# Activation sums without the shift, another order of the second modulation's sums and loads, and the last pair's sums one group later, in a layer of a diffusion backbone

## The chip, the cores and the metric

The kernel runs on one core of one Trainium2 chip. The metric is the time of one execution on the device in microseconds (us). The engines of the core are TensorE (PE, matrix products; PEld are its weight loads), VectorE (DVE), ScalarE (ACT), GpSimd (POOL) and SyncE (SP), whose queue starts the transfers between the chip's memory (HBM) and the core's (SBUF).

## The reference

A latent stream of 512 tokens of 2048 channels goes through one layer: a token mixer, and then the MLP that this change is about.

```python
h = modulate(rms_norm(x, norm2_gain[layer]), sh2, sc2)
x = x + g2[:, None, :] * squared_relu_mlp(h, w_ff1[layer], w_ff2[layer])
...
def modulate(h, shift, scale):
    return h * (1 + scale[:, None, :]) + shift[:, None, :]
...
def squared_relu_mlp(h, w1, w2):
    return jnp.square(jax.nn.relu(h @ w1)) @ w2
```

`w_ff1` is 2048 x 8192 and `w_ff2` 8192 x 2048, all in float32. The modulation's shift `sh2`, scale and gate `g2` are columns of `silu(c) @ w_ada + b_ada`, a matrix of 2048 x 12288 that is read for one row of `c`.

## The kernel before

Every float32 product is made of three: an operand is split into a high part (rounded to fp32r, the format in which TensorE works fast) and a low part (what is left), and hi x hi, lo x hi and hi x lo are added in the same PSUM bank. The high part is a copy by ScalarE, the low part a subtraction by VectorE or GpSimd. So each weight block (`raw`, 128 x 1024, 512 KB) that SP loads passes ScalarE (`w_hi`), then VectorE (`w_lo`), then TensorE.

Each engine's program is written out by hand in order, with semaphores between them. An engine that waits holds up all that is written behind the wait.

The normed, scaled activations lie in `x_t`, 128 channels x 512 tokens for each of 16 blocks `kt`. The shift (`mod2[:, 1]`) is added by ScalarE when it writes `h_hi` and by VectorE when it writes `h_lo`. The first product begins with two pairs of column blocks done plainly: "first units" (six weight blocks that are loaded ahead, of which 4 and 5 are split into `third_hi` and `third_lo`, since these lie over a part of `x_res`, the residual, which has to be copied out to HBM as `x_kept` before; the semaphore of that copy is `x_stored`), which go through `kt` in order, and then the second pair.

After that come 15 groups (g = 0 to 14) of two pairs each, by a scheme of seven products in the manner of Strassen: the weights are quartered (B11, B12, B21, B22) and the activations too (low or high half of the channels, EARLY or LATE tokens), and the products are of sums of quarters. A group has 14 units, and its weight sums `t1` to `t4` are made by VectorE in place in `raw` (`sum_t1` to `sum_t4`). The activations' sums are made once, ahead of group 0 (`comb_raw`, S1 to S4, 128 x 2048 each), from `x_t`, to which ScalarE adds the shift (`add_bias`, sixteen instructions), and are rounded by `comb_round` and `comb_low`.

The squared outputs (`hid`) are the activations of the second product, whose groups are numbered on, 15 to 30. It needs sums too: for each pair VectorE makes them (`half_sums`, four instructions), ScalarE rounds them (`half_split`), VectorE takes the low parts (`half_low`), and SP stores the whole to HBM (`store_pair`, 1792 KB). There is one buffer, so ScalarE's `half_square` of the next pair waits for the landing of the store (`hid_stored`), and the `w_hi` behind it on ScalarE wait too. Pair 2g is handled early in group g, and pair 2g+1 late.

In groups 1 to 12 the gate of the MLP is worked out on the side, 64 parts of `w_ada` (256 KB each): SP loads part q (`load_ada3`) into one of two slots, VectorE multiplies and adds it (`ada3_step`, of which a group has five, numbered 0 to 4).

## Time and profile before

| what | us |
|---|---|
| median of three runs | 2527.88 |
| the runs | 2524.41 to 2530.48 |
| the profiled execution, its own time | 2518.72 |
| its span in the trace | 2516.9 |

The profiled execution is one of its own, and its trace is where the durations below are from. In it TensorE is busy 2411.5 us (96% of the span), VectorE 1891.1 (75%), ScalarE 1005.4 (40%), GpSimd 368.3 (15%). An engine's busy time says little by itself here; where TensorE waits, and for which engine, is read from the rows further below. A duration of a matrix product in the trace is longer than the step from one to the next, since they overlap.

### The profile page before, as it was taken

How to read it: one execution, taken by the hardware profiler on the slowest of the kernel's cores; microseconds unless marked ns; L12 is line 12 of the kernel's file. 1: busy time of each engine (PE TensorE's matmuls, PEld its weight loads, DVE VectorE, ACT ScalarE, POOL GpSimd, SP SyncE). 2: the span in 40 equal slices, each digit the busy share in tenths (PEclk: the TensorE clock that was granted, in tenths of full speed). 3: DMA queues.
4: the chain of work that ended last, by engine and by line, in shares of the span. 5: the costliest groups of instructions: out<-in, count | busy, mean ns of one | idle time of the engine just before them, and what ended most of it. 6: DMA issues, size and time to landing. Idle time of an engine off the chain costs nothing.

```text
span 2516.9 us, 36905 instructions
## 1 busy us (share of the span) xinstructions
PE 2411.5 (96%) x14008; PEld 2094.7 (83%) x14008; DVE 1891.1 (75%) x2143; ACT 1005.4 (40%) x1243; POOL 368.3 (15%) x154
## 2 busy tenths in 40 slices
PE   5999999999999999999899999999998999999997
PEld 3689888888888887787799999999987888888885
DVE  4356557777777535667889898989878889889988
ACT  4244322222322223225555555555553333343433
POOL 0100243333333443343100000000000000000000
PEclk9999999999999999999999999999999999999998
DMA  9945543333333652465365656565669888998883
GB/s 363 365 126 166 189 162 118 105 104 108 101 108 117 209 192 92 160 209 189 129 243 197 247 190 249 185 247 189 233 248 326 301 318 288 369 340 282 320 304 128
DMA packets 186344, 536.06 MB, mean 213 GB/s; under 512 B 15600, under 2 KB 15856, under 8 KB 179056
## 3 DMA queue, kind: packets, MB, share of 16 engines
q1 hardware_dynamic: 185792, 533.89, 60.0%
q8 instruction: 80, 1.31, 0.2%
q10 hardware_dynamic: 432, 0.54, 0.1%
q14 instruction: 40, 0.33, 0.0%
HBM read 467.26 MB, written 67.12 MB: 212 GB/s over the span
## 4 chain that ended last, share of the span: by engine, by line
PE 39%; issue 27%; DVE 13%; POOL 9%; DMA 8%; ACT 2%; SPq 1%; POOLq 0%; DVEq 0%; ACTq 0%
POOL w_lo L549 9%; PE banks L2192 6%; PE banks L2193 6%; PE banks L2194 6%; DVE w_lo L1460 5%; DMA raw<-in_w_stream 4%; PE banks L2156 2%; PE banks L2158 2%; PE banks L2157 2%; DMA ada_w<-in_w_ada 2%; PE banks L1773 2%; PE banks L1775 2%; PE banks L1774 2%; DVE raw L1467 1%; DVE half L1421 1%
## 5 line engine op out<-in xcount | busy, mean ns | idle before, releaser
L868 ACT ACTIVATE w_hi<-raw 128x1024 fp32r<-128x1024 f32 x434 | 451.9, 1057 | 423.1 <-PE banks L2194 226.7
L1460 DVE TENSOR_TENSOR w_lo<-raw,w_hi 128x1024 fp32r<-128x1024 f32 x434 | 523.6, 1219 | 82.6 <-ACT w_hi L868 82.6
L583 ACT ACTIVATE w_hi<-raw 128x1024 fp32r<-128x1024 f32 x186 | 197.4, 1061 | 736.4 <-PE banks L1761 487.7
L549 POOL TENSOR_TENSOR w_lo<-raw,w_hi 128x1024 fp32r<-128x1024 f32 x144 | 353.3, 2454 | 819.8 <-ACT w_hi L583 819.8
L2192 PE MATMUL banks<-w_hi,hid 128*128 128x512 f32 x896 | 351.5, 392 | 13.1 <-DVE w_lo L1460 6.2
L2193 PE MATMUL banks<-w_lo,hid 128*128 128x512 f32 x896 | 350.3, 391 | 0.0
L2194 PE MATMUL banks<-w_hi,hid 128*128 128x512 f32 x896 | 350.3, 391 | 0.0
L1759 PE MATMUL banks<-h_hi,w_hi 128*128 128x512 f32 x720 | 289.1, 402 | 0.0
L2156 PE MATMUL banks<-h_hi,w_hi 128*128 128x256 f32 x960 | 274.5, 286 | 12.4 <-DVE w_lo L1460 6.8
L1761 PE MATMUL banks<-h_hi,w_lo 128*128 128x512 f32 x720 | 281.0, 390 | 0.0
L1760 PE MATMUL banks<-h_lo,w_hi 128*128 128x512 f32 x720 | 280.6, 390 | 0.0
L1128 DVE SCALAR_TENSOR_TENSOR ada_acc<-ada_w,cs,ada_acc 128x512 f32<-128x512 f32 x180 | 213.1, 1184 | 83.2 <-DMA ada_w<-in_w_ada 76.6
L2157 PE MATMUL banks<-h_lo,w_hi 128*128 128x256 f32 x960 | 273.3, 285 | 0.0
L2158 PE MATMUL banks<-h_hi,w_lo 128*128 128x256 f32 x960 | 273.2, 285 | 0.0
L2156 PE MATMUL banks<-comb,w_hi 128*128 128x256 f32 x720 | 206.1, 286 | 9.8 <-DVE w_lo L1460 7.0
L2192 PEld LDWEIGHTS banks<-w_hi,hid 128*128 128x128 f32 x896 | 169.2, 189 | 52.7 <-DVE w_lo L1460 7.7
L2157 PE MATMUL banks<-comb,w_hi 128*128 128x256 f32 x720 | 203.7, 283 | 0.0
L2158 PE MATMUL banks<-comb,w_lo 128*128 128x256 f32 x720 | 203.6, 283 | 0.0
L2194 PEld LDWEIGHTS banks<-w_hi,hid 128*128 128x128 f32 x896 | 169.2, 189 | 35.7
L2193 PEld LDWEIGHTS banks<-w_lo,hid 128*128 128x128 f32 x896 | 169.1, 189 | 34.6
L2156 PEld LDWEIGHTS banks<-h_hi,w_hi 128*128 128x128 f32 x960 | 186.0, 194 | 14.4 <-DVE w_lo L1460 8.0
L2158 PEld LDWEIGHTS banks<-h_hi,w_lo 128*128 128x128 f32 x960 | 186.0, 194 | 0.0
(277 smaller groups left out, 4470.8 us busy)
## 6 DMA issues: line engine op xcount, KB each, us to landing
raw<-in_w_stream SPq DMA_DIRECT2D x440, 512.0 KB, 4.8
hid<-hid_kept SPq DMA_DIRECT2D x112, 1024.0 KB, 7.1
ada_w<-in_w_ada SPq DMA_DIRECT2D x160, 512.0 KB, 5.0
hid_kept<-half SPq DMA_DIRECT2D x32, 1792.0 KB, 6.8
ada_w<-in_w_ada SPq DMA_DIRECT2D x64, 256.0 KB, 6.5
x_tok<-in_x SPq DMA_DIRECT2D x4, 1024.0 KB, 9.1
x_res<-in_x SPq DMA_DIRECT2D x4, 1024.0 KB, 8.0
x_kept<-x_res SPq DMA_DIRECT2D x4, 1024.0 KB, 9.7
```

The lines of the kernel that those rows point to most:

```text
L549: pool.tensor_tensor(w_lo[:, r % 2], raw[:, r], w_hi[:, r % 2].bitcast(F32), ALU.subtract).then_inc(lo_done, 1)
L868: act.activation(operand_w(par, i)[0], raw_of(o), ACT.Copy).then_inc(hi_done, 1)
L1460: dve.tensor_tensor(lo, raw_of(OPERAND[i // 2] + i % 2), hi.bitcast(F32), ALU.subtract).then_inc(lo2_done, 1)
L1759: pe.matmul(dst, wh, hi[:, kt], start=(kt == 0), stop=False)
L1760: pe.matmul(dst, wh, lo[:, kt], start=False, stop=False)
L1761: mm = pe.matmul(dst, wl, hi[:, kt], start=False, stop=(kt == KT - 1))
L2156: pe.matmul(dst, wh[:, cols_k], xh, start=(p in (0, 1, 3) and k == 0), stop=False, skip_group_check=True)
L2157: pe.matmul(dst, wh[:, cols_k], xl, start=False, stop=False, skip_group_check=True)
L2158: mm = pe.matmul(dst, wl[:, cols_k], xh, start=False, stop=(k == 7), skip_group_check=True)
L2192: pe.matmul(dst, xh, wh[:, ws_], start=start, stop=False, skip_group_check=True)
L2193: pe.matmul(dst, xh, wl[:, ws_], start=False, stop=False, skip_group_check=True)
L2194: mm = pe.matmul(dst, xl, wh[:, ws_], start=False, stop=(h == 1 and k == 1), skip_group_check=True)
```

## The change

It has three parts.

The activations' sums are formed from `x_t` without the shift. S3 and S4 are differences in which it cancels; S2 and S1 still need a shift, S2 that of the high channels and S1 the sum of both, a new tile `comb_bias`. It is added while they are rounded, in eight pieces of 128 x 256 on ScalarE and eight on VectorE each, in place of one instruction of 128 x 2048. The sixteen `add_bias` are gone. The order of VectorE's and ScalarE's work ahead of group 0 and in it changes, and `third_hi` of units 4 and 5 stands behind the blocks 11 and 13 of `h_hi`, where it stood behind all sixteen.

Steps 1 and 2 of the modulation's sums move ahead in the group, step 3 too by one `w_lo`; of SP's loads for them q+3 and q+4 go out earlier, and the store of pair 2g+1 follows B11's loads.

In group 14 SP issues the store and B21's loads ahead of the first load of `hid`, and the three next ones behind B22's. The sums of the last pair, 31, with their rounding and store, go from group 15 into group 16.

```diff
@@ -462,36 +463,35 @@
 
                 q = 16 * ((g - 1) // 3) + (0, 6, 11)[(g - 1) % 3]
                 if g == 1:
-                    sp.wait_ge(comb_ready, 4)
+                    sp.wait_ge(comb_ready, 24)
                     load_ada3(0)
                     load_ada3(1)
                 if g:
                     store_pair(2 * g)
                     load_ada3(q + 2)
+                    load_ada3(q + 3)
                 next_operand(g, B12)
                 next_operand(g, B12 + 1)
                 if g:
-                    load_ada3(q + 3)
+                    load_ada3(q + 4)
                 next_operand(g, B11)
                 next_operand(g, B11 + 1)
+                store_pair(2 * g + 1)
+                next_operand(g, B21)
+                next_operand(g, B21 + 1)
                 if g == F1_GROUPS - 1:
                     sp.wait_ge(hid_stored, 16 * 4)
                     sp.wait_ge(unit_used, 14 * g + U_RING + 6)
                     load_hid(0, 0)
-                    load_hid(0, 1)
-                if g:
-                    load_ada3(q + 4)
-                store_pair(2 * g + 1)
-                next_operand(g, B21)
-                next_operand(g, B21 + 1)
-                if g == F1_GROUPS - 1:
-                    sp.wait_ge(unit_used, 14 * g + U_RING + 8)
-                    load_hid(0, 2)
-                    load_hid(0, 3)
                 if g:
                     load_ada3(q + 5)
                 next_operand(g, B22)
                 next_operand(g, B22 + 1)
+                if g == F1_GROUPS - 1:
+                    load_hid(0, 1)
+                    sp.wait_ge(unit_used, 14 * g + U_RING + 8)
+                    load_hid(0, 2)
+                    load_hid(0, 3)
                 if g:
                     load_ada3(q + 6)
...
@@ -512,21 +512,20 @@
                 sp.wait_ge(unit_used, 14 * g + (U_RING + 2 * p + 2))
                 load_hid(b, p)
 
-            def group_loads(g, b, after_f1=False):
-
-                if after_f1:
-                    store_pair(PAIRS - 2)
+            def group_loads(g, b):
+
                 for p, o in enumerate((None, B12, B11, B21, B22, None, None)):
                     next_hid(g, b, p)
                     if o is not None:
                         next_operand(g, o)
                         next_operand(g, o + 1)
-                    if p == 2 and after_f1:
-                        store_pair(PAIRS - 1)
-
-            group_loads(F1_GROUPS, 1, True)
+
+            store_pair(PAIRS - 2)
+            group_loads(F1_GROUPS, 1)
+            store_pair(PAIRS - 1)
+            group_loads(F1_GROUPS + 1, 2)
             sp.wait_ge(hid_stored, 16 * PAIRS)
-            with sp.Fori(1, BLOCKS - 1) as g:
+            with sp.Fori(2, BLOCKS - 1) as g:
                 group_loads(g + F1_GROUPS, g + 1)
             sp.wait_ge(g2_stored, 16)
...
@@ -827,22 +826,12 @@
             act.activation(stat[:, 6:10], stat[:, 6:10], ACT.Sqrt, bias=stat[:, 63:64], scale=1.0 / D).then_inc(root, 1)
             keep_turned(3)
 
-            def add_bias(kt):
-
-                act.wait_ge(prep_lo, kt + 1)
-                act.activation(x_t[:, kt], x_t[:, kt], ACT.Identity, bias=mod2[:, 1, kt:kt + 1]).then_inc(biased, 1)
-
             for kt in range(KT):
                 act.wait_ge(scaled, kt + 1)
                 act.activation(h_hi[:, kt], x_t[:, kt], ACT.Identity, bias=mod2[:, 1, kt:kt + 1]).then_inc(prep_hi, 1)
-                if kt in (2, 3):
-                    first_hi_unit(kt)
-                if kt >= 2:
-                    add_bias(kt - 2)
-            first_hi_unit(4)
-            first_hi_unit(5)
-            add_bias(KT - 2)
-            add_bias(KT - 1)
+                if kt in (2, 3, 11, 13):
+                    first_hi_unit({2: 2, 3: 3, 11: 4, 13: 5}[kt])
+            act.wait_ge(prep_lo, KT)
 
             def relu(i, w, used, first=False):
...
                 act.wait_ge(comb_made, made)
-                act.activation(dst, src, ACT.Copy).then_inc(comb_hi, 1)
+                act.activation(dst, src, ACT.Copy).then_inc(comb_hi, 8)
+
+            def comb_round_biased(dst, src, bias):
+
+                for k in range(KT // 2):
+                    act.activation(dst[:, k], src[:, k], ACT.Identity, bias=bias[:, k:k + 1]).then_inc(comb_hi, 1)
 
             def keep_part(g, n, dst, src):
 
...
@@ -932,17 +926,18 @@
             hi_next(U_MLP, 1, 0)
             half_split(0)
             hi_next(U_MLP, 1, 1)
-            comb_round(0, comb_r[:, 1, 0], comb_raw[1], 1)
-            relu(2, 2, U_MLP + 6)
-            comb_round(1, comb_r[:, 0, 0], comb_raw[0], 3)
+            comb_round(0, comb_r[:, 1, 0], comb_raw[1], 3)
             act.wait_ge(comb_made, 4)
             operand_hi(0, 0, 0)
             operand_hi(0, 0, 1)
+            comb_round_biased(comb_r[:, 0, 0], comb_raw[0], mod2[:, 1, KT // 2:KT])
+            relu(2, 2, U_MLP + 6)
             comb_round(2, comb_r[:, 2, 0], comb_raw[2], 4)
+            operand_hi(0, 0, 2)
             relu(3, 3, U_MLP + 8)
-            comb_round(3, h_hi[:, 0:KT // 2, LATE], comb_s1[:], 4)
-            operand_hi(0, 0, 2)
             operand_hi(0, 0, 3)
+            act.wait_ge(comb_bias_made, 1)
+            comb_round_biased(h_hi[:, 0:KT // 2, LATE], comb_s1[:], comb_bias[:])
             half_split(1)
             act.wait_ge(hid_made, 4)
             for i in range(4, 14):
...
@@ -1518,25 +1515,27 @@
                 half_low(2 * g if g else 1)
                 sum_t4(g, 0)
                 operand_low(g, par, 5)
+                if g == 0:
+                    comb_low_biased(24, h_lo[:, lo_rows, LATE], comb_s1[:], h_hi[:, lo_rows, LATE], comb_bias[:])
+                ada3_step(g, 1)
                 sum_t4(g, 1)
                 sum_t1(g, 0)
                 operand_low(g, par, 6)
                 operand_low(g, par, 7)
                 sum_t1(g, 1)
                 join(g, 0, part[2], f1_chain(par, "y"))
+                ada3_step(g, 2)
                 operand_low(g, par, 8)
                 if g:
                     half_sums(2 * g + 1)
-                    ada3_step(g, 1)
                 else:
-                    comb_low(2, comb_r[:, 2, 1], comb_raw[2], comb_r[:, 2, 0])
+                    comb_low(24, comb_r[:, 2, 1], comb_raw[2], comb_r[:, 2, 0])
                 operand_low(g, par, 9)
-                ada3_step(g, 2)
                 operand_low(g, par, 10)
                 if g:
                     half_low(2 * g + 1)
+                ada3_step(g, 3)
                 operand_low(g, par, 11)
-                ada3_step(g, 3)
                 operand_low(g, par, 12)
                 operand_low(g, par, 13)
                 join(g, 1, part[0], f1_chain(par, "x"))
...
@@ -1656,46 +1651,50 @@
 
                 dve.tensor_tensor(dst, a, b, op).then_inc(comb_made, 1)
 
-            def comb_low(n, dst, src, hi):
-
-                dve.wait_ge(comb_hi, n + 1)
-                dve.tensor_tensor(dst, src, hi.bitcast(F32), ALU.subtract).then_inc(comb_ready, 1)
-
+            def comb_low(made, dst, src, hi):
+
+                dve.wait_ge(comb_hi, made)
+                dve.tensor_tensor(dst, src, hi.bitcast(F32), ALU.subtract).then_inc(comb_ready, 8)
+
+            def comb_low_biased(made, dst, src, hi, bias):
+
...
+                    dve.scalar_tensor_tensor(dst[:, k], src[:, k], bias[:, k:k + 1], hi[:, k].bitcast(F32), ALU.add, ALU.subtract).then_inc(comb_ready, 1)
+
+            dve.tensor_tensor(comb_bias[:], mod2[:, 1, lo_rows], mod2[:, 1, hi_rows], ALU.add).then_inc(comb_bias_made, 1)
+            comb_sum(comb_s1[:], x_t[:, lo_rows, LATE], x_t[:, hi_rows, LATE], ALU.add)
+            dve.wait_ge(comb_made, 1)
+            comb_sum(comb_raw[0], comb_s1[:], x_t[:, lo_rows, EARLY], ALU.subtract)
+            dve.wait_ge(x_stored, 16 * TT)
+            comb_sum(comb_raw[1], x_t[:, lo_rows, EARLY], x_t[:, lo_rows, LATE], ALU.subtract)
             square(0, 0, 0)
             square(1, 1, 0)
             half_sums(0)
-            dve.wait_ge(biased, 8)
-            dve.wait_ge(x_stored, 16 * TT)
-            comb_sum(comb_raw[1], x_t[:, lo_rows, EARLY], x_t[:, lo_rows, LATE], ALU.subtract)
-            half_low(0)
-            dve.wait_ge(biased, 16)
-            comb_sum(comb_s1[:], x_t[:, lo_rows, LATE], x_t[:, hi_rows, LATE], ALU.add)
-            dve.wait_ge(comb_made, 2)
-            comb_sum(comb_raw[0], comb_s1[:], x_t[:, lo_rows, EARLY], ALU.subtract)
             dve.wait_ge(comb_made, 3)
             dve.wait_ge(unit_used, U_MLP + 6)
             comb_sum(comb_raw[2], x_t[:, hi_rows, EARLY], comb_raw[0], ALU.subtract)
+            half_low(0)
             operand_low(0, 0, 0)
             operand_low(0, 0, 1)
-            comb_low(0, comb_r[:, 1, 1], comb_raw[1], comb_r[:, 1, 0])
+            comb_low(8, comb_r[:, 1, 1], comb_raw[1], comb_r[:, 1, 0])
+            comb_low_biased(8, comb_r[:, 0, 1], comb_raw[0], comb_r[:, 0, 0], mod2[:, 1, hi_rows])
             square(2, 0, 1)
-            comb_low(1, comb_r[:, 0, 1], comb_raw[0], comb_r[:, 0, 0])
             sum_t3(0, 0)
             sum_t2(0, 0)
+            operand_low(0, 0, 2)
             sum_t3(0, 1)
             square(3, 1, 1)
-            operand_low(0, 0, 2)
-            comb_low(3, h_lo[:, lo_rows, LATE], comb_s1[:], h_hi[:, lo_rows, LATE])
             for g in range(F1_GROUPS):
                 f1_dve(g, g % 2)
-            group_dve(F1_GROUPS, 1, 0, True, True, True)
-            group_dve(F1_GROUPS + 1, 0, 0)
+            group_dve(F1_GROUPS, 1, 0, True, True, PAIRS - 2)
+            group_dve(F1_GROUPS + 1, 0, 0, late=PAIRS - 1)
             with dve.Fori(1, 4) as k:
                 for i in range(2):
```

The order of the rows on the engines follows. First ScalarE, from the fifteenth of the sixteen blocks to the work behind them, before the change (a bracket names the semaphores that an instruction waits for; `mod_64` is `mod2`):

```order
L837 ACTIVATE h_hi<-x_t,mod_64 128x512 [waits scaled]
L833 ACTIVATE x_t<-x_t,mod_64 128x512 [waits prep_lo]
L837 ACTIVATE h_hi<-x_t,mod_64 128x512 [waits scaled]
L833 ACTIVATE x_t<-x_t,mod_64 128x512 [waits prep_lo]
L790 ACTIVATE third_hi<-raw 128x1024 [waits x_stored,raw_landed0]
L790 ACTIVATE third_hi<-raw 128x1024 [waits x_stored,raw_landed1]
L833 ACTIVATE x_t<-x_t,mod_64 128x512 [waits prep_lo] x2
L852 ACTIVATE relu_sb<-banks 128x512 [waits unit_used] x2
L583 ACTIVATE w_hi<-raw 128x1024 [waits raw_landed2,unit_used]
```

And after it, from the fifth block on:

```order
L831 ACTIVATE h_hi<-x_t,mod_64 128x512 [waits scaled] x8
L789 ACTIVATE third_hi<-raw 128x1024 [waits x_stored,raw_landed0]
L831 ACTIVATE h_hi<-x_t,mod_64 128x512 [waits scaled] x2
L789 ACTIVATE third_hi<-raw 128x1024 [waits x_stored,raw_landed1]
L831 ACTIVATE h_hi<-x_t,mod_64 128x512 [waits scaled] x2
L841 ACTIVATE relu_sb<-banks 128x512 [waits unit_used,prep_lo]
L841 ACTIVATE relu_sb<-banks 128x512 [waits unit_used]
L582 ACTIVATE w_hi<-raw 128x1024 [waits raw_landed2,unit_used]
```

The two `third_hi` with their wait for `x_stored` now stand ahead of four and of two of the `h_hi`, and the instructions at L833, `add_bias`, are gone.

Second VectorE in one of the groups 1 to 12, from the join ahead of the eighth `w_lo` (`part`) to the twelfth, before (L1411 to L1416 are `half_sums`, L1421 `half_low`, `ada_acc` the modulation's sums, `half` the half that is stored):

```order
L1454 TENSOR_TENSOR part_114<-banks,part_114 128x512
L1460 TENSOR_TENSOR w_lo<-raw,w_hi 128x1024
L1411 TENSOR_TENSOR half<-half 128x256
L1412 TENSOR_TENSOR half<-half 128x256
L1414 TENSOR_TENSOR half<-half 128x256
L1416 TENSOR_TENSOR half<-half 128x256
L1443 SCALAR_TENSOR_TENSOR ada_acc_128<-ada_w_127,cs,ada_acc_128 128x512
L1460 TENSOR_TENSOR w_lo<-raw,w_hi 128x1024
L1443 SCALAR_TENSOR_TENSOR ada_acc_128<-ada_w_127,cs,ada_acc_128 128x512
L1460 TENSOR_TENSOR w_lo<-raw_129,w_hi 128x1024
L1421 TENSOR_TENSOR half<-half 128x7x256
L1460 TENSOR_TENSOR w_lo<-raw_129,w_hi 128x1024
```

And after it, where these lines have the numbers L1408 to L1413 and L1418:

```order
L1451 TENSOR_TENSOR part_115<-banks,part_115 128x512
L1440 SCALAR_TENSOR_TENSOR ada_acc_129<-ada_w_128,cs,ada_acc_129 128x512
L1457 TENSOR_TENSOR w_lo<-raw,w_hi 128x1024
L1408 TENSOR_TENSOR half<-half 128x256
L1409 TENSOR_TENSOR half<-half 128x256
L1411 TENSOR_TENSOR half<-half 128x256
L1413 TENSOR_TENSOR half<-half 128x256
L1457 TENSOR_TENSOR w_lo<-raw,w_hi 128x1024
L1457 TENSOR_TENSOR w_lo<-raw_130,w_hi 128x1024
L1418 TENSOR_TENSOR half<-half 128x7x256
L1440 SCALAR_TENSOR_TENSOR ada_acc_129<-ada_w_128,cs,ada_acc_129 128x512
L1457 TENSOR_TENSOR w_lo<-raw_130,w_hi 128x1024
```

Between the four sums and `half_low` there are now two `w_lo` and no `ada_acc`; one `ada_acc` stands ahead of the eighth `w_lo`, and one more, not in these rows, further up behind the fifth.

Third SP's queue at the end of the first product, from B12's loads of group 14 on, before (`in_w_stream` are the weights, L416 the store, L421 a load of `hid` of 1 MB):

```order
L440 DMA raw_129<-in_w_stream 128x1024 x2
L440 DMA raw<-in_w_stream 128x1024 x2
L421 DMA hid<-hid_kept 128x4x512 x2
L416 DMA hid_kept<-half 128x3584
L440 DMA raw_129<-in_w_stream 128x1024 x2
L421 DMA hid<-hid_kept 128x4x512 x2
L440 DMA raw<-in_w_stream 128x1024 x2
L421 DMA hid<-hid_kept 128x4x512 x3
```

And after it (L441, L417 and L422 are the same three):

```order
L441 DMA raw_130<-in_w_stream 128x1024 x2
L441 DMA raw<-in_w_stream 128x1024 x2
L417 DMA hid_kept<-half 128x3584
L441 DMA raw_130<-in_w_stream 128x1024 x2
L422 DMA hid<-hid_kept 128x4x512
L441 DMA raw<-in_w_stream 128x1024 x2
L422 DMA hid<-hid_kept 128x4x512 x6
```

The store and the two loads of B21 stand ahead of the first `hid` now, one `hid` ahead of B22's loads where there were four, and the rest behind them.

## Rows read from the trace of the kernel before

**Rows 1.** waits of TensorE, 1276-1868 us: total, times, longest:

```profile
PE banks L2156 <- DVE mod L1135: 5.6, 4, 1.8
PE banks L2156 <- DVE w_lo L1460: 5.4, 16, 0.5
PE banks L2156 <- ACT part L883: 2.7, 4, 0.8
```

**Rows 2.** timeline of ACT, 1192 to 1206 us: start, us, engine, line:

```profile
1193.05 0.72 ACT L837 ACTIVATE h_hi<-x_t,mod 128x512 fp32r<-128x512 f32 x1
...
1200.35 2.01 ACT L790 ACTIVATE third_hi<-raw 128x1024 fp32r<-128x1024 f32 x2 [0.68 <-DMA x_kept<-x_res]
```

**Rows 3.** timeline of SP's queue, 1180 to 1190 us:

```profile
1185.60 3.52 SPq L452 DMA_DIRECT2D x_kept<-x_res  x4
```

**Rows 4.** timeline of POOL, 1172 to 1212 us:

```profile
1179.92 5.28 POOL L563 TENSOR_TENSOR w_lo<-raw,w_hi 128x1024 fp32r<-128x1024 f32 x2 [12.83 <-ACT w_hi L790]
1201.49 4.72 POOL L563 TENSOR_TENSOR third_lo<-raw,third_hi 128x1024 fp32r<-128x1024 f32 x2 [16.29 <-ACT third_hi L790]
```

**Rows 5.** timeline of DVE, 1177 to 1186 us:

```profile
1178.06 0.75 DVE L1392 SCALAR_TENSOR_TENSOR h_lo<-x_t,mod,h_hi 128x512 fp32r<-128x512 f32 x1
...
1181.11 1.83 DVE L1392 SCALAR_TENSOR_TENSOR h_lo<-x_t,mod,h_hi 128x512 fp32r<-128x512 f32 x1 [0.32 <-ACT h_hi L837]
```

**Rows 6.** timeline of PE, 1190 to 1240 us:

```profile
1191.39 0.39 PE L2104 MATMUL banks<-h_hi,w_hi 128*128 128x512 f32 x1
...
1203.91 0.50 PE L1759 MATMUL banks<-h_hi,third_hi 128*128 128x512 f32 x1 [1.48 <-POOL third_lo L563]
...
1238.33 0.58 PE L2156 MATMUL banks<-h_hi,w_hi 128*128 128x256 f32 x1 [5.53 <-DVE w_lo L1460]
```

**Rows 7.** a window: busy of PE, PEld, DVE, ACT, POOL; clock; DMA; GB/s:

```profile
1237.00:1243.00 6.00, 4.67 (x22) 4.67 (x23) 5.97 (x8) 0.00 (x0) 0.00 (x0) 0.50 0.00 0
```

**Rows 8.** timeline of DVE, where group 1 begins:

```profile
1273.53 2.36 DVE L1460 TENSOR_TENSOR w_lo<-raw,w_hi 128x1024 fp32r<-128x1024 f32 x2 [4.11 <-ACT w_hi L868]
```

**Rows 9.** timeline of DVE in group 5:

```profile
1470.54 0.74 DVE L1443 SCALAR_TENSOR_TENSOR ada_acc<-ada_w,cs,ada_acc 128x512 f32<-128x512 f32 x1
...
1474.48 2.02 DVE L1421 TENSOR_TENSOR half<-half 128x1792 fp32r<-128x1792 f32 x1
...
1485.00 2.36 DVE L1460 TENSOR_TENSOR w_lo<-raw,w_hi 128x1024 fp32r<-128x1024 f32 x2 [3.18 <-ACT w_hi L868]
```

**Rows 10.** timeline of DVE in group 13:

```profile
1808.37 1.22 DVE L1460 TENSOR_TENSOR w_lo<-raw,w_hi 128x1024 fp32r<-128x1024 f32 x1
1811.16 1.23 DVE L1460 TENSOR_TENSOR w_lo<-raw,w_hi 128x1024 fp32r<-128x1024 f32 x1 [1.58 <-ACT w_hi L868]
1812.30 2.02 DVE L1421 TENSOR_TENSOR half<-half 128x1792 fp32r<-128x1792 f32 x1
```

**Rows 11.** timeline of DVE: second half_low of groups 1, 12 and 14:

```profile
1303.43 2.02 DVE L1421 TENSOR_TENSOR half<-half 128x1792 fp32r<-128x1792 f32 x1
...
1771.99 2.02 DVE L1421 TENSOR_TENSOR half<-half 128x1792 fp32r<-128x1792 f32 x1
...
1853.00 2.02 DVE L1421 TENSOR_TENSOR half<-half 128x1792 fp32r<-128x1792 f32 x1
```

**Rows 12.** waits of DVE, 1276-1868 us:

```profile
DVE ada_acc L1443 <- DMA ada_w<-in_w_ada: 22.0, 4, 6.0
```

**Rows 13.** timeline of SP's queue at the end of group 14:

```profile
1858.33 7.45 SPq L440 DMA_DIRECT2D raw<-in_w_stream  x1
```

**Rows 14.** timeline of DVE where group 15 begins:

```profile
1867.99 2.36 DVE L1460 TENSOR_TENSOR w_lo<-raw,w_hi 128x1024 fp32r<-128x1024 f32 x2 [8.20 <-ACT w_hi L868]
...
1875.70 1.23 DVE L1467 TENSOR_TENSOR raw<-raw,raw 128x1024 f32<-128x1024 f32 x1 [4.75 <-DMA raw<-in_w_stream]
```

**Rows 15.** waits of TensorE, 1868-1936 us:

```profile
PE banks L2192 <- DVE w_lo L1460: 6.2, 4, 4.4
PE banks L2192 <- DVE y L1497: 4.2, 2, 2.1
```

More of the change, by code:

```diff
@@ L1550, in f1_dve, with group_dve @@
                 sum_t3(g + 1, 1)
-            def group_dve(g, par, n, first=False, after=True, after_f1=False, scaled=None):
+            def group_dve(g, par, n, first=False, after=True, late=None, scaled=None):
                 operand_low(g, par, 3)
-                if after_f1:
-                    half_sums(2 * g)
+                if late is not None:
+                    half_sums(late)
                 sum_t2(g, 1)
                 operand_low(g, par, 4)
-                if after_f1:
-                    half_low(2 * g)
+                if late is not None:
+                    half_low(late)
                 sum_t4(g, 0)
```

21 lines of the change are left out of this document (11 added, 10 removed).

## The prediction

> **What bounds the kernel now.** I read the page first (TensorE is busy nearly all the span), then the waits of TensorE by stretch, then the timelines of the other engines around each wait. In the 15 groups of the first product TensorE waits little: 5.6 us for the second modulation's last sums, 5.4 us in 16 pieces for `w_lo`, 2.7 us for ScalarE's parts [rows 1], 13.7 us over some 590. No edit to those groups can gain more than that. The reader is to see, though, that these short waits are the outside of a loop that sets the groups' period. The second `half_low` of groups 1 and 12 starts at 1303.43 and 1771.99 [rows 11]: 468.56 / 11 = 42.60 us a group. Its links, in group 5 [rows 9]: `half_low` at 1474.48, then the store of that half, its landing, ScalarE's `half_square` and the next `w_hi`, which are queued behind the landing, and VectorE's first `w_lo` of group 6 at 1485.00, 10.52 later, after 3.18 us of idling for that `w_hi`. From there to the next `half_low` VectorE works almost without a gap. What VectorE is given between a group's first `w_lo` and its second `half_low` therefore lengthens the period one for one; what it is given behind `half_low` fills idle time. The two other places with waits are the way into the first product (5.53 us at 1238.33 [rows 6], with 4.67 us of work around it at a granted clock of 0.50, 1.2 of 2.4 GHz [rows 7], worth 2.3 us) and the way out of it (4.4 us for a `w_lo`, twice 2.1 for VectorE's y sums [rows 15]).
>
> The profiled execution took 2518.72 us, 9.2 less than the median 2527.88. I sum against the former and add the difference to the median. Less than 0.2% (5 us) can't be told from no change.
>
> **Part A, the sums without the shift.** Sixteen `add_bias` of ScalarE go. In that stretch ScalarE follows VectorE: `h_hi` comes once in 1.32 us with an `add_bias` between, so removing them shortens nothing there. What counts is the place of `third_hi` 4 and 5. They wait for `x_stored`, the landing of the four `x_kept` copies, issued from 1185.60 to 1189.1 [rows 3]; before, ScalarE came to them after everything else, and had to idle 0.68 us still, until 1200.35 [rows 2]. Now unit 4 stands behind `h_hi` 11. That one started at 1193.05 and takes 0.72 [rows 2], so ScalarE arrives at 1193.8 and stands there 6.6 us, for nothing in the change issues those copies earlier. Queued behind it are `h_hi` 12 to 15, so VectorE's `h_lo` 12, so TensorE's products of token block 12. In the second half of the first units TensorE started at 1191.39 and went through eight blocks, 48 products, until 1203.91 - 1.48 = 1202.43 [rows 6], 0.23 us a product; it wants block 12 after 24 of them, at 1196.9. The conversion takes 1.0 (2.01 for two), `h_hi` 12 another 0.7: 1202.1. Then `h_lo` 12 meets GpSimd's `third_lo`, which follows the conversion as it did at 1201.49, 2.4 us each (4.72 for two) [rows 4]. `h_lo` takes 0.75 alone, and 1.83 at 1181.11, while GpSimd had such an instruction from 1179.92 on [rows 4, 5]; I take that it ends when GpSimd's first one does, 1204.3. (The Trainium skill, "SBUF — State Buffer", section "SBUF: two separate sides", says that VectorE and GpSimd share a port by an exclusive lock held for a whole instruction; the stretched rows agree with it. By that rule the block would come at 1204.3, by the single duration at 1202.9.) So TensorE waits 7.4 us, then has 24 products, 5.5 us, of which about 2.4 are lost again to the lower clock, as in [rows 7]: the second pair starts at 1212.2 in place of 1203.91, 8.3 late. Its own 1.48 us wait is gone in that. If the clock holds and the lock costs nothing, 4 us late; that is the lower end.
>
> Into group 0 VectorE's new order (the large sums first, rounding in pieces, S1's and S4's low parts later) shortens the 5.53 us wait but gives shorter ones in later units, since the sums are the same elements and the pieces cost VectorE 8 x 0.34 us or so against about 2.3 for one large instruction. I walked group 0 with these durations and got waits of 2.1, 2.6, 1.3 and 3.3 us in place of 7.9 with its clock; what the late start hides of the earlier operations is nearly used up by them. At group 1's first `w_lo`, 1273.53 before [rows 8], I have 1279.6. **A: +6.** Ends: all of the 7.9 given back, +8.3 - 7.9 = 0; nothing given back and the pieces slower, +9.
>
> **Part B, order of the modulation's sums and their loads, groups 1 to 12.** Steps 1 and 2 of 0.66 us each stood between the second `half_sums` and `half_low`. There they cost nothing: from the end of the sums to `half_low` it is 1470.54 to 1474.48, 3.94 us, with both steps between [rows 9], and 1808.37 to 1812.30, 3.93 us, in group 13, which has none, and where the tenth `w_lo` idles 1.58 us for ScalarE instead [rows 10]. The stretch is set by `half_split` and a `w_hi` on ScalarE. The change puts both steps ahead of the sums, where VectorE had no gap, so the second `half_low` comes 1.32 us later, and with it the store, the landing and the next group. Step 3 stood behind `half_low` and does still. 12 x 1.32 = 15.8. The eighth `w_lo` had short idle times, 1.8 us over the groups, which the steps now fill: 14.0. The loads that go out earlier could give something back only in the four groups where VectorE idles for a part, 22.0 us in all, at most 6.0 [rows 12]; that part is q+5, whose load stands behind B21 and the store as before, so I take 0. TensorE's 13.7 us of waits are no cover: a group that takes 1.3 longer adds 1.3 to them. **B: +14.** Ends: 0, if the sums hide the steps; +16, with nothing absorbed.
>
> **Part C, the end of the first product.** The store of the second half of group 14 now stands ahead of two loads of `hid` (1 MB each). Its `half_low` starts at 1853.00 [rows 11] and the next group's first `w_lo` at 1867.99, 8.20 us idle before it [rows 14]: 15.0 us, against 10.5 in group 5 [rows 9]. So 4.5 us come back there. B22's load, issued at 1858.33 behind the `hid` loads with 7.45 us of back pressure [rows 13], let VectorE's `raw` sum idle 4.75 us until 1875.70 [rows 14], 17.4 us after the issue. Three of the four `hid` loads, 3 MB, no longer stand before it. (The Trainium skill, "DMA: Bandwidth & Descriptors", section "Queues, rings and completion order", has descriptors taken in the order of the ring but transfers completed out of order; by strict order B22 would land near 1868, by the rows' spread the loads share the rate, and I take 1870.) The first sums of group 15 follow with some 5 us of lateness left. The last pair's half moves one group on: 3.4 us of VectorE and one store leave group 15, whose y wait of 2.1 goes, and come to group 16, where I put 3 to 5 us of new waits. Of the 10.4 us in [rows 15] about half returns. **C: -5.5**; ends -12 (all of it, clock too) and +3.
>
> **Sum.** 6 + 14 - 5.5 = +14.5: 2518.72 becomes 2533.2, and the median 2527.88 becomes 2542.4.
>
> **Rivals.**
> *Other side, faster:* the parts' earlier loads draw q+5's landing with them, since two of a group's five loads have left the stretch before it. Then the 5.8 to 6.0 us idle times shrink to the 3.3 us for the store, 8.7 us in four groups; and if ScalarE rather than VectorE is what holds the eighth `w_lo` as well, B's +14 is absent. It decides from the point where q+5 lands by 10.5 us after `half_low`. For it: those idle times are the longest in the stretch [rows 12]. Against: its issue stays behind the store. With A +6 and C -5.5 it gives -8, 2520. Chance 0.10.
> *A without the stall:* the copies land by 1193.8. For it: they are only 4 MB, issued by 1189.1. Against: the 0.68 us idle at 1200.35 [rows 2]. The second pair would then start up to 1.5 earlier than before [rows 6] in place of 8.3 later, and group 0 keep what the new order takes off its 7.9 us; A about -9.5, total -1, 2527. Chance 0.08.
> *B hidden:* VectorE has slack ahead of the sums that the rows do not show as idle, as where it waits for TensorE's joins. Total +0.5, 2528. Chance 0.08.
> *C gives nothing:* the moved half and its store collide in group 16 with `hid` loads; C +3, total +23, 2551. Chance 0.12.
>
> **How the numbers follow.** The forecast has 0.62, alone from 2534 to 2549 (A 3 to 9, B 10 to 16, C -9 to -3, not all at once). Slower by over 0.2%: 0.62 + 0.12 and a little of the two middle cases, 0.76; same 0.14; faster 0.10. From 2526 to 2556 leaves out the rival on the other side and about as much beyond.
>
> **What would show it.** A: an idle time of ScalarE before the first `third_hi`, ending by `x_kept` near 1200.35, and a TensorE wait of 7 us near 1197 to 1204 for `h_lo`. B: the second `half_low` 43.8 us apart, the same 3.9 us from sums to `half_low` but an idle tenth `w_lo`; TensorE's waits up by over ten. C: the first `w_lo` of group 15 some 10.5 us behind `half_low`, no y wait in 15, one in 16. Wrong if: the copies land early, the period stays 42.6, or group 16 loses more than 15 gains.

## The result and the profile after

The changed kernel takes 2550.56 us in the median (2549.11 to 2550.88, four runs) against 2528.20 before: a ratio of 1.0089, 95% interval 1.0071 to 1.0106. It is slower by 22.4 us, where 14.5 were forecast, and 2542.4 predicted. The profiled execution took 2549.11, with a span of 2547.1.

Traces are compared place by place, and each is counted from the issue of the four `x_kept` copies (1185.60 before [rows 3], 1186.67 after). The second `half_low` of group 1 comes 117.83 us behind it before [rows 11] and 131.24 after: 13.4 later. From there to the same instruction of group 12 it is 478.98 us against 468.56: 10.4 more. From the one in group 14 (1877.08) to the end of the span it is 670.0 against 663.9, 6.1 more, of which less than half is part C's doing (below). With 1.1 for the later start and -0.8 for groups 13 and 14 these make the 30.2 us between the two spans. That is more than the 22.4 between the medians, since the first trace of before is of an execution 9.5 us below the median of its series. A second trace of the kernel before (among the experiments) is of an execution of 2524.86 us, near the median; against it the same terms are 13.2, 8.9, 3.4, 0.3 and -1.8, in sum 24.0.

On the way in, ScalarE's timeline of the changed kernel has the stall that was forecast:

```profile
1194.11 0.73 ACT L831 ACTIVATE h_hi<-x_t,mod 128x512 fp32r<-128x512 f32 x1 [0.59 <-DVE x_t L1380]
1201.45 1.06 ACT L789 ACTIVATE third_hi<-raw 128x1024 fp32r<-128x1024 f32 x1 [6.61 <-DMA x_kept<-x_res]
1202.41 1.32 ACT L831 ACTIVATE h_hi<-x_t,mod 128x512 fp32r<-128x512 f32 x2
...
1261.35 0.60 ACT L877 ACTIVATE part<-banks 128x512 f32<-128x512 f32 x1 [7.72 <-DVE h_lo L1663]
```

The bracket is ScalarE's idle time and what ended it: 6.61 us for the copies, ahead of the first `third_hi`, where it was 0.68 [rows 2]. The last line is another wait, of 7.72 us, in group 0, ahead of `part` (ScalarE's copy of a finished PSUM bank), which I had not seen coming. TensorE's timeline shows what both cost:

```profile
1205.54 0.79 PE L2103 MATMUL banks<-h_hi,w_hi 128*128 128x512 f32 x1 [7.34 <-DVE h_lo L1389]
...
1213.79 0.40 PE L1758 MATMUL banks<-h_hi,third_hi 128*128 128x512 f32 x1
...
1245.64 0.58 PE L2155 MATMUL banks<-h_hi,w_hi 128*128 128x256 f32 x1 [3.88 <-DVE w_lo L1457]
1262.05 0.55 PE L2155 MATMUL banks<-comb,w_hi 128*128 128x256 f32 x1 [9.12 <-issue]
```

7.34 us for `h_lo` where nothing stood, 3.88 for a `w_lo` in place of 5.53 [rows 6], and 9.12 that the trace puts down to "issue", that is, to nothing that it shows. What ended last before it is ScalarE's `part`, from 1261.35 to 1261.95. The line at 1213.79 is the start of the second pair. VectorE's timeline of the same place has the work that ScalarE waits for:

```profile
1203.15 2.33 DVE L1389 SCALAR_TENSOR_TENSOR h_lo<-x_t,mod,h_hi 128x512 fp32r<-128x512 f32 x1 [6.43 <-ACT h_hi L831]
...
1256.93 1.22 DVE L1457 TENSOR_TENSOR w_lo<-raw,w_hi 128x1024 fp32r<-128x1024 f32 x1
1258.07 3.25 DVE L1663 SCALAR_TENSOR_TENSOR h_lo<-comb_s,comb_bias,h_hi 128x256 fp32r<-128x256 f32 x8
```

The eight low parts of S1 end at 1261.32, and ScalarE's `part` starts at 1261.35.

In groups 1 to 12 the second `half_low` moves as forecast. VectorE's timeline in group 5 of the changed kernel:

```profile
1486.64 0.74 DVE L1440 SCALAR_TENSOR_TENSOR ada_acc<-ada_w,cs,ada_acc 128x512 f32<-128x512 f32 x1
1487.29 1.22 DVE L1457 TENSOR_TENSOR w_lo<-raw,w_hi 128x1024 fp32r<-128x1024 f32 x1
...
1489.90 1.22 DVE L1457 TENSOR_TENSOR w_lo<-raw,w_hi 128x1024 fp32r<-128x1024 f32 x1
1492.69 1.23 DVE L1457 TENSOR_TENSOR w_lo<-raw,w_hi 128x1024 fp32r<-128x1024 f32 x1 [1.58 <-ACT w_hi L857]
1493.84 2.02 DVE L1418 TENSOR_TENSOR half<-half 128x1792 fp32r<-128x1792 f32 x1
```

From the end of the four sums to `half_low` it is 1489.90 to 1493.84, 3.94 us with no step between, the same as with two [rows 9], and the tenth `w_lo` idles 1.58 us as in group 13 [rows 10]. The time that the steps filled is idle now. TensorE's waits from 1276 to 1890 us answer to [rows 1]:

```profile
PE banks L2155 <- DVE w_lo L1457: 15.5, 20, 1.3
PE banks L2155 <- ACT part L877: 6.7, 8, 1.0
PE banks L2155 <- DVE mod L1132: 5.2, 4, 1.7
```

27.4 us in place of 13.7. VectorE's waits for the modulation's parts in that stretch are unchanged [rows 12]:

```profile
DVE ada_acc L1440 <- DMA ada_w<-in_w_ada: 22.7, 4, 5.9
```

At the end of the first product, ScalarE and SP's queue in the changed kernel (the first line of SP with its time of issue, and the time until SP got on):

```profile
1884.48 14.45 SPq L422 DMA_DIRECT2D hid<-hid_kept  x6
...
1905.14 4.63 SPq L417 DMA_DIRECT2D hid_kept<-half  x1
```

```profile
1922.15 1.15 ACT L888 ACTIVATE half<-relu_sb 128x512 f32<-128x512 f32 x2 [15.71 <-DMA hid_kept<-half]
```

The waits of TensorE from 1860 to 1960 us, which answer to [rows 15] (`y` is VectorE's copy, L1494, or addition, L1497, of a finished bank of the second product), and the two waits that make up the first line:

```profile
PE banks L2191 <- DVE y L1494: 10.5, 2, 6.5
PE banks L2191 <- DVE y L1497: 2.1, 1, 2.1
```

```profile
1907.48 0.76 PE L2191 MATMUL banks<-w_hi,hid 128*128 128x512 f32 x1 [3.94 <-DVE y L1494]
1926.78 0.77 PE L2191 MATMUL banks<-w_hi,hid 128*128 128x512 f32 x1 [6.54 <-DVE y L1494]
```

The store of pair 30 goes out behind six `hid` loads and lands 17.0 us after its issue; ScalarE stands 15.71 us for it, with the later `w_hi` of group 15 queued behind. VectorE's timeline shows which of the two `y` waits goes with that store:

```profile
1893.50 1.23 DVE L1464 TENSOR_TENSOR raw<-raw,raw 128x1024 f32<-128x1024 f32 x1 [2.75 <-DMA raw<-in_w_stream]
...
1906.12 1.22 DVE L1494 COPY y<-banks 128x1024 f32<-128x1024 f32 x1
...
1924.28 1.23 DVE L1457 TENSOR_TENSOR w_lo<-raw,w_hi 128x1024 fp32r<-128x1024 f32 x1 [9.00 <-ACT w_hi L857]
1925.42 1.22 DVE L1494 COPY y<-banks 128x1024 f32<-128x1024 f32 x1
```

The first `y` copy follows the `raw` sum without a gap, 12.62 us behind it as before the change, and ended when the store had only just been issued. The second stands behind a `w_lo` for which VectorE idled 9.00 us, and that `w_lo` behind the `w_hi` which ScalarE had queued behind the store.

### The profile page after: what moved, and what is told of

Same layout as the page of the kernel before. It is cut to its first block, busy times and chain, and to the rows that moved or that the text cites. A ratio compares the mean times of both kernels' runs of the same rounds, so it can differ in the third digit from the quotient of the medians.

```text
span 2547.1 us, 36875 instructions
## 1 busy us (share of the span) xinstructions
PE 2419.2 (95%) x14008; PEld 2093.6 (82%) x14008; DVE 1893.6 (74%) x2158; ACT 999.1 (39%) x1241; POOL 370.5 (15%) x154
## 4 chain that ended last, share of the span: by engine, by line
PE 44%; issue 26%; DVE 11%; POOL 9%; DMA 6%; ACT 2%; SPq 0%; POOLq 0%; DVEq 0%; ACTq 0%
POOL w_lo L548 8%; PE banks L2191 7%; PE banks L2193 7%; PE banks L2192 7%; DVE w_lo L1457 4%; PE banks L2155 3%; DMA raw<-in_w_stream 3%; PE banks L2157 3%; PE banks L2156 3%; DMA hid_kept<-half 2%; PE banks L1772 2%; PE banks L1774 2%; PE banks L1773 2%; PE banks L1758 1%; PE banks L1759 1%
## 5 line engine op out<-in xcount | busy, mean ns | idle before, releaser
L2191 PE MATMUL banks<-w_hi,hid 128*128 128x512 f32 x896 | 353.4, 394 | 12.8 <-DVE y L1494 10.5
L2155 PE MATMUL banks<-comb,w_hi 128*128 128x256 f32 x720 | 206.3, 287 | 27.6 <-DVE w_lo L1457 11.7
L2191 PEld LDWEIGHTS banks<-w_hi,hid 128*128 128x128 f32 x896 | 169.1, 189 | 52.4 <-issue 13.7
L2156 PEld LDWEIGHTS banks<-h_lo,w_hi 128*128 128x128 f32 x960 | 183.0, 191 | 0.0
```

The lines of the kernel that those rows point to most:

```text
L2155: pe.matmul(dst, wh[:, cols_k], xh, start=(p in (0, 1, 3) and k == 0), stop=False, skip_group_check=True)
L2156: pe.matmul(dst, wh[:, cols_k], xl, start=False, stop=False, skip_group_check=True)
L2191: pe.matmul(dst, xh, wh[:, ws_], start=start, stop=False, skip_group_check=True)
```

## The experiments

All twelve kernels were timed in five rounds beside the kernel before, whose median was then 2524.7 to 2526.2 us; ratios are to it. "Start" is the second `half_low` of group 1, counted from the issue of the copies (117.8 us before, 131.2 after), "period" the mean of groups 1 to 12 (42.60 and 43.54).

Two cautions. Differences in us to "the changed kernel" are to the median 2550.56 of its first series, unless said otherwise. The kernel before stood at 2528.20 there and at 2524.86 in the series of four of the runs below (`third_hi` late, S1's low parts, part B undone, its loads undone), so such a difference is uncertain by some 3 us. And the start differs between traces that have the same work up to there: 117.8 to 118.2 in the three traces of the kernel before and before with an unused tile, 129.6 to 132.4 in five with the changed order (the changed kernel twice, the loads undone, part C undone, the pair back).

**The changed kernel again.**

> The changed kernel itself, once more, to have it on the same chip beside the others of this series. Every theory: the ratio to the kernel before again near 1.009, 2545 to 2552 us.

1.0108 (1.0090 to 1.0127), 2553.35 us, 1.4 above what was expected; start 129.6, period 43.54 again. The loss is 22.4 us by the medians of the first series and 28.7 by those of this one.

**Part A, the stall.** Of the changed kernel:

```diff
-                if kt in (2, 3, 11, 13):
-                    first_hi_unit({2: 2, 3: 3, 11: 4, 13: 5}[kt])
+                if kt in (2, 3):
+                    first_hi_unit(kt)
+            first_hi_unit(4)
+            first_hi_unit(5)
```

> The changed kernel with third_hi of units 4 and 5 behind all sixteen h_hi again. Theory (ScalarE's wait for x_kept at third_hi, with four h_hi queued behind it, cost the way into the first product 10 us of start, most of it kept to the end): TensorE's wait of 7.3 us for h_lo is gone, its first product of group 0 starts some 10 us earlier, and the time falls from 2550.6 by 6 to 11, to 2540 to 2545. Rival (the way in is set by group 0, where ScalarE's part waits for the low parts of S1 and the loads of B12 and B21 for the store of pair 0, so that an earlier start is spent waiting): within 2 us of 2550.6.

2544.41 us, 1.0075 (1.0061 to 1.0089): 6.1 less than the changed kernel. Start 123.9, 7.4 earlier; ScalarE's wait for the copies is 1.41 us and TensorE's 7.34 us wait for `h_lo` is gone. The wait of 9.12 in group 0 remains as 7.76. So the stall is shown, and cost what is left of it at the start, some 6 to 8 us, not all of its 8.8.

**Part A, S1's low parts.** Of the changed kernel:

```diff
-            operand_hi(0, 0, 2)
             relu(3, 3, U_MLP + 8)
-            operand_hi(0, 0, 3)
             act.wait_ge(comb_bias_made, 1)
             comb_round_biased(h_hi[:, 0:KT // 2, LATE], comb_s1[:], comb_bias[:])
+            operand_hi(0, 0, 2)
+            operand_hi(0, 0, 3)
...
             square(3, 1, 1)
+            comb_low_biased(24, h_lo[:, lo_rows, LATE], comb_s1[:], h_hi[:, lo_rows, LATE], comb_bias[:])
             for g in range(F1_GROUPS):
...
-                if g == 0:
-                    comb_low_biased(24, h_lo[:, lo_rows, LATE], comb_s1[:], h_hi[:, lo_rows, LATE], comb_bias[:])
```

> The changed kernel with S1 rounded by ScalarE ahead of the third w_hi of group 0, and S1's low parts taken by VectorE ahead of group 0, as before the change, not behind its sixth w_lo. Theory (ScalarE's keep_part of group 0 now waits for S1's low parts, because part 2 lies over comb_s1, and holds up the fifth unit's products): the 9.1 us wait of TensorE in group 0 shrinks to 1 to 3 us and the time falls by 4 to 8, to 2543 to 2547. Rival (that wait is only late because the weights come late, and another takes its place): within 2 us of 2550.6.

2547.01 us, 1.0091 (1.0076 to 1.0107), start 127.9, 3.3 earlier than changed. TensorE's 9.12 us are gone. Of its waits in group 0 the first, 3.56 us, stood in the changed kernel as 3.88; the other two, 4.13 us together, have taken the place of the 9.12:

```profile
1245.36 0.58 PE L2154 MATMUL banks<-h_hi,w_hi 128*128 128x256 f32 x1 [3.56 <-DVE w_lo L1457]
1251.47 0.39 PE L2154 MATMUL banks<-h_hi,w_hi 128*128 128x256 f32 x1 [1.65 <-DVE w_lo L1457]
1257.09 0.36 PE L2154 MATMUL banks<-comb,w_hi 128*128 128x256 f32 x1 [2.48 <-DVE w_lo L1457]
```

The mechanism holds, the price is just below what was expected: the trace gives 3.3 us (2 to 4, as the starts differ), the time 3.5, and by the ratio it can't be told from nothing. VectorE has the eight pieces to do in any case, and now does them ahead of a `w_lo`.

**Part A, mended at three places.** As the two before, together, and `half_low(0)` ahead of S4's sum:

```diff
+            half_low(0)
             dve.wait_ge(comb_made, 3)
             dve.wait_ge(unit_used, U_MLP + 6)
             comb_sum(comb_raw[2], x_t[:, hi_rows, EARLY], comb_raw[0], ALU.subtract)
-            half_low(0)
```

> The changed kernel with part A mended at three places, B and C as changed: third_hi behind all h_hi, S1's rounding and low parts ahead of group 0, and half_low of pair 0 ahead of S4's sum, as before the change. Theory (these three places are what A cost; the sums without the shift themselves cost nothing): no ScalarE wait ahead of the part of group 0, B12 loads issued within 1 us of S4's sum, and 10 to 15 us off the changed kernel's time. Rival (only the order of waits changes): 7 us off or less, no more than the first of the places alone gave.

2542.18 us, 1.0067 (1.0050 to 1.0084): 8.4 us off the changed kernel's first median, 11.2 off its second, which is of the same series. Start 121.0, 10.2 earlier; ScalarE's wait ahead of `part` is gone. The first two places alone gave 7.4 and 3.3, so the third added nothing that shows. B12's loads do go out earlier than in the changed kernel (1226.82 in this trace, 38.6 us behind the copies, against 45.4), but with the first place alone they did so too (38.7). And what `half_low` gains by the new order, S4's sum loses:

```profile
1204.73 4.33 DVE L1652 TENSOR_TENSOR comb_raw<-comb_s,x_t 128x2048 f32<-128x2048 f32 x1
1208.99 4.48 DVE L1652 TENSOR_TENSOR comb_raw<-x_t 128x2048 f32<-128x2048 f32 x1
...
1220.37 2.02 DVE L1420 TENSOR_TENSOR half<-half 128x1792 fp32r<-128x1792 f32 x1 [1.77 <-ACT half L848]
1222.32 4.47 DVE L1652 TENSOR_TENSOR comb_raw<-x_t,comb_raw 128x2048 f32<-128x2048 f32 x1
```

In the changed kernel this `half_low` takes 4.23 us and the three sums 2.29, 2.28 and 2.29: in either order the one of the last two that comes second runs beside GpSimd's `w_lo`. The first two sums, 4.2 us longer here, now run beside GpSimd's `third_lo`, from which the stall had kept them away; with the first place alone it is the same (4.33 and 4.46), so its 7.4 us have that loss in them.

**Part B undone**, steps and loads as in the change's minus lines.

> The changed kernel with part B undone: steps 1, 2 and 3 of the modulation's sums and SP's loads for them in their old places. Theory (steps 1 and 2 in front of the second half_sums lengthen the loop through the store by up to 1.32 us a group): period of groups 1 to 12 back from 43.5 to 42.6 us, the time falls by 10 to 13, to 2538 to 2541. Rival (groups are paced by TensorE, and the slower period is that run's clock): within 3 us of 2550.6.

2539.06 us, 1.0057 (1.0043 to 1.0071), 11.5 less than the changed kernel, and 10.0 less than the next run, of the same series, in which the steps stand as changed. Period 42.50. TensorE's waits from 1276 to 1876 us are back at 14.5 us:

```profile
PE banks L2156 <- DVE mod L1133: 6.6, 4, 2.4
PE banks L2156 <- DVE w_lo L1458: 6.0, 16, 0.5
PE banks L2156 <- ACT part L878: 1.9, 3, 0.8
```

**The loads of part B undone, the steps kept.**

```diff
                     load_ada3(q + 2)
-                    load_ada3(q + 3)
                 next_operand(g, B12)
                 next_operand(g, B12 + 1)
+                if g:
+                    load_ada3(q + 3)
+                next_operand(g, B11)
+                next_operand(g, B11 + 1)
                 if g:
                     load_ada3(q + 4)
-                next_operand(g, B11)
-                next_operand(g, B11 + 1)
                 store_pair(2 * g + 1)
```

> The changed kernel with SP's loads for the modulation's sums in their old places, the steps on VectorE as changed. Theory (the steps' place on VectorE is what costs, the loads' place nothing): within 2 us of 2550.6. Rival (the earlier loads of 256 KB share the rate with the stores and make these land later): the time falls by 6 or more, to 2544 or less, and the period to under 43.0.

2549.10 us, 1.0098 (1.0083 to 1.0114), period 43.58: the loads cost and give nothing that shows. It is the steps.

**Part C undone**, both its halves as in the change's minus lines.

> The changed kernel with part C undone: hid loads of group 14 ahead of the store and between B21 and B22, and the last pair's sums, rounding and store in group 15. The prediction's step (C gains 5.5 us): the time rises by 4 to 7. Rival, from the trace of the changed kernel (from the second half_low of group 14 to the fifth unit's products of group 16 it took 82.2 us before and 81.7 after, since the store of pair 30 now lands 17 us after its issue and a 6.5 us wait stands in group 15): within 2 us of the changed kernel.

2549.03 us, 1.0096 (1.0080 to 1.0113). From the second `half_low` of group 14 to the end it is 668.7 us, against 670.0 and 670.4 in the two traces of the changed kernel, and the median is 4.3 us below that of the changed kernel in the same series. No gain of 5.5 us is there; if anything C costs a little.

**The last pair alone back in group 15**, SP's new order in group 14 kept: `half_sums(31)` to the store again in group 15, as the change's minus lines have them.

> The changed kernel with the last pair's sums, rounding and store back in group 15, SP's new order of the hid loads in group 14 kept. Theory (moving the pair on saves group 15's y wait and costs the same in group 16; the store of pair 30 behind six hid loads costs): from the second half_low of group 14 to the end 669 to 673 us against 670 changed and 668.7 with both undone. Rival (the pair's move is the loss): 667 us or less.

2551.49 us, 1.0098 (1.0082 to 1.0113); 672.9 us from group 14's `half_low` to the end. So by the traces the pair's move takes some 3 us off the 4 that SP's new order puts on. The store of pair 30 lands 17.4 us after its issue here too, and the second `y` wait is 6.95 us; with both halves of C undone these are 7.4 and 1.79. The other half alone, the old order with the pair moved, was not tried.

**A mended at the three places and B undone, C kept**; then **C undone too**, so that only the sums without the shift, mended, are left.

> As the run before it, and part B undone too, so that of the change the sums without the shift and part C are left. Theory (A's places 10 to 15 us, B 10 to 12 us, additive): ratio to the kernel before 0.997 to 1.001. Rival (the losses cover each other): 1.003 or more.

> The changed kernel with everything undone but the sums without the shift: part A mended at its three places, B and C as before the change. Theory (mended A costs 1 to 3 us in the way in, B and C nothing): ratio to the kernel before 1.000 to 1.002, and 1 to 3 us less than the same with part C, since C cost 1.5 us from the end of group 14 on. Rival (C gains as predicted): 4 us or more above the same with part C.

2531.59 us, 1.0022 (1.0012 to 1.0033), between what the theory and its rival expected, and 2528.21, 1.0011 (1.0002 to 1.0020). Between these two, of two series, C costs 3.4 us in the medians (the intervals overlap), 1.2 from group 14's `half_low` to the end of the traces (670.5 and 669.3); the traces differ by 2.9 in groups 1 to 12 as well, where the kernels are the same. TensorE's waits from 1850 to 1990 us, first with C, then without:

```profile
PE banks L2193 <- DVE y L1497: 11.3, 2, 7.3
PE banks L2193 <- DVE y L1500: 2.5, 2, 2.3
```

```profile
PE banks L2196 <- DVE w_lo L1459: 5.4, 3, 3.8
PE banks L2196 <- DVE y L1496: 3.5, 2, 1.8
PE banks L2196 <- DVE y L1499: 1.6, 1, 1.6
```

13.8 against 10.5. And ScalarE's wait for the store of pair 30, first with C, then without:

```profile
1905.58 1.15 ACT L891 ACTIVATE half<-relu_sb 128x512 f32<-128x512 f32 x2 [16.47 <-DMA hid_kept<-half]
```

```profile
1897.49 1.16 ACT L892 ACTIVATE half<-relu_sb 128x512 f32<-128x512 f32 x2 [6.10 <-DMA hid_kept<-half]
```

With C the store was issued at 1887.81, behind six `hid` loads between 1867.29 and 1881.61; without, at 1889.67, behind three of 1870.82 to 1875.73. It landed 17.8 and 7.8 us later. None of these kernels beats the one before; the sums without the shift, mended, come within 3 us of it.

**The kernel before again, and before with an unused tile.** In the first trace of before TensorE went through the second product's 128x512 products faster than in any trace with the change: 882 in 200 us (2250 to 2450) against 870 or 871. Two runs asked why.

> The kernel before itself, for a second trace of it. In its first trace 882 products of the second MLP product fit in 200 us, in each of eight traces with the change 870 or 871. Theory one (the step between products is set by something that the change brings): 879 to 882 again, time within 2 us of the kernel before. Theory two (it is a matter of the single execution): 870 or so, and a span 5 us or more longer than in the first trace.

> The kernel before with nothing but the new small tile comb_bias set aside, unused; it moves all work tiles (hid, w2_hi, half and the others) by 128 bytes in each partition. Theory one in the form that the place of the tiles sets the step between products: 870 products in 200 us of the second MLP product, and 5 to 8 us more than the kernel before. Theory two, or another cause: within 2 us of the kernel before.

2524.19 us, 0.9991 (0.9979 to 1.0003), and with the tile 2525.91, 0.9998 (0.9989 to 1.0007). Windows of 100 us in which TensorE doesn't wait, first of the second trace of before, then of before with the tile, then of the changed kernel (busy time and count of PE come first, the granted clock behind POOL's):

```profile
2350.00:2450.00 100.00, 100.00 (x443) 82.83 (x442) 93.29 (x82) 40.23 (x41) 0.00 (x0) 1.00 0.82 292
```

```profile
2350.00:2450.00 100.00, 100.00 (x436) 81.58 (x435) 92.99 (x81) 39.49 (x40) 0.00 (x0) 1.00 0.80 287
```

```profile
2350.00:2450.00 100.00, 100.00 (x436) 81.59 (x435) 91.17 (x80) 40.83 (x45) 0.00 (x0) 1.00 0.86 317
```

443 products without the tile, 436 with it, 1.6% fewer, at the same granted clock. So theory one is right on the step: 128 bytes of displacement make it longer, and the change brings that displacement with it. On the time it is wrong: with the tile the kernel takes no measurably longer. Part of the reason is in the traces: from 1990 to 2500 us TensorE is busy all 510 us with the tile, and goes through 2218 products, and without it 507 us with 2234 and 2230, so that the shorter step is partly given back in waits. From group 14's `half_low` to the end it is 663.9 and 666.7 without the tile, 668.9 with it. Against the second trace without the tile these 2.2 us come back in groups 1 to 12, whose period is 42.54 us with the tile and 42.73 without, and in groups 13 and 14; whether that is more than chance is open, and executions of the kernel before differ by 9 us among themselves.

## Why the prediction was right, and where it was not

**Direction, range and forecast.** Slower was forecast with 0.76, and 2550.56 lies in 2526 to 2556. The likeliest case ended at 2549, so the time lies 1.6 us above it. Of the sum 6 + 14 - 5.5, the runs show about 10 to 12, 11 and 1 to 3, that is 22 to 26, where two series of the same kernel gave 22.4 and 28.7. The direction came from what was forecast, the stall and B. That the time is still in the range is owed to the range's width: A lies above its own upper end of +9, C close to its own of +3, and both miss the same way. That the total of the rival "C gives nothing", 2551, is so near is luck, since it has A at half of what it cost.

**Part A, +6: the mechanism was right, the term half its size.** The stall is as forecast (ScalarE 6.61 us against 6.6, TensorE 7.34 against 7.4; the 24 products behind its wait took 8.25 us at a mean granted clock of 0.70 (1205 to 1215 us), against 5.5 + 2.4; the second pair starts 8.8 us late, counted from the copies, against 8.3). `h_lo` 12 beside GpSimd took 2.33 us, started at 1203.15 and ended at 1205.48; GpSimd's pair of `third_lo` ran 1202.58 to 1207.72. It is the term for group 0 that failed: "waits of 2.1, 2.6, 1.3 and 3.3 us in place of 7.9" were 3.88 and 9.12, and group 0 added some 3 us where I had it give 2 back (13.4 at the start, less 1.3 for B's share in group 1, is 12.1; by the second trace of the changed kernel 10.4). The sum did not follow from its own terms either: the four waits add up to 9.3, more than the 7.9 that they replace, so that by them A is 8.3 + 9.3 - 7.9 = 9.7; the +6 rests on the end of the walk, 1279.6, alone. The step that failed is a wait of ScalarE that the prediction does not name: `keep_part` of group 0 now waits for 24 of `comb_ready`, where it waited for 3, since part 2 lies over `comb_s1`, and the last 8 of the 24 are S1's low parts, moved behind the sixth `w_lo`. The runs on the two places give 7.4 and 3.3 us at the start, and 10.2 with both and the third.

**Part B, +14: right in mechanism, a little large.** The period grew by 0.94 us, not 1.32 less 0.15; with group 1's own 1.3 it is 11.7 us, of which 0.8 come back in groups 13 and 14, which have no steps (80.2 us together against 81.0 before). Undoing B gave 11.5, or 10.0 within its series. The steps' place on VectorE makes all of it, the loads' place none. A little more was absorbed than the eighth `w_lo` showed.

**Part C, -5.5: the sign is wrong.** Two of its steps came out. The first `w_lo` of group 15 stands 10.7 us behind `half_low` (1887.79 less 1877.08; 10.5 forecast), and the `raw` sum idles 2.75 us in place of 4.75 [rows 14]. And TensorE comes to the first `y` copy of group 15 sooner: its waits up to there were 0.92 and 4.37 us for a `w_lo` and 2.03 for the copy before, and are 3.94 us for the copy now, so that 3.4 us come back. The step that failed is "y wait of 2.1 goes" from group 15 and "3 to 5 us of new waits" in 16. The second `y` wait of group 15 grew from 2.13 to 6.54 us, which takes 4.4 back, and group 16 has 2.06 in place of 2.53. SP issues six loads of `hid` in one piece ahead of the store of pair 30, where there were three, 14 us ahead of it, and the store landed 17.0 us after its issue, 8.0 before the change. I had put the loads behind B22 at no cost; the work that they delay, the store and ScalarE's `half_square` with the `w_hi` behind it, is what they cost. The runs with C, without it and with the pair alone put back tie the loss to SP's new order and the long `y` wait to the late store; that the six loads ahead of it make it late is read from the queue, and which of them would have to stay in front was not tried.

**What the sum left out.** The new tile's own place: it makes the step between products of the second MLP product 1.6% longer, which I had no term for. By the kernel before with the tile alone it costs nothing that the time shows, so it has no term in the account above, though 2.2 to 5.0 us of the longer end of the traces go with it (668.9 us against 666.7 and 663.9).

**The rivals.** "Other side": VectorE's waits for the parts are 22.7 us in four, as before, so the earlier loads drew nothing with them. "A without the stall": the copies landed at 1201.4. "B hidden": the period says no. "C gives nothing" is what happened in kind, at about half its +3 and one group earlier than I had it.

## What to carry to other kernels

A wait that is brought forward on an in-order engine takes with it all that is queued behind it; the way to see its price is to list, for each wait that an edit adds or renumbers, who else waits there, on every engine, buffers that lie over each other included. Work may stand for nothing in the latency of another engine (two steps between the sums and `half_low`), and the same work one place earlier costs most of its length in every turn of the loop (0.94 of 1.32 us here). Of transfers that are put off, ask which one is issued behind them: here the store that ends a wait landed 17.0 us after its issue with six loads ahead of it, the last 6 us before, and 8.0 with three that had gone out 14 us before.

## What had not been expected of the hardware

The place of the tiles by 128 bytes a partition changed the step between TensorE's products of the second MLP product by 1.6% (443 against 436 in 100 us) at the same granted clock of 1.00. It was 443 in both traces without the new tile, 436 or 437 in those with it. What about the place does it was not looked into.

Beside GpSimd, VectorE's subtraction of 128x2048 took 4.33 to 4.48 us, against 2.28 to 2.29 without. (The Trainium skill, "SBUF — State Buffer", section "SBUF: two separate sides", states an exclusive lock of the shared port for a whole instruction; the doubled durations here agree with it.)
